# The head of a two-layer decoder trunk: input in four pieces, first weights in eight columns

## The chip, the cores and the metric

The kernel runs on one core of a Trainium2 chip. The metric is the device time of one execution in microseconds (us); three executions are timed, and their median counts. One execution was also recorded by the hardware profiler; all rows below are from it.

## What is computed

Two layers (DEPTH = 2) of a trunk over 256 tokens (SEQ) of 1024 features (D_MODEL), all in float32. Each layer is a half-step SwiGLU block, a mixer of three branches (short convolution, state-space, windowed attention), and a second half-step SwiGLU block, each behind a layer norm of the residual:

```python
def swiglu(x, w_gate, w_up, w_down):
    return (jax.nn.silu(x @ w_gate) * (x @ w_up)) @ w_down
...
    for l in range(DEPTH):
        x = layer_norm(ALPHA * x + 0.5 * swiglu(x, ffn1_w_gate[l], ffn1_w_up[l], ffn1_w_down[l]),
                       ln1_g[l], ln1_b[l])
...
```

The change touches only the first steps of the first `swiglu`: loading `x` and the first 256 columns of `ffn1_w_gate` and `ffn1_w_up`, and the product of the two.

## The kernel before

**Precision.** Each float32 matrix is split into two parts that TensorE multiplies: a high part (`w_hi`, `xT[:, c, 0]`), a cast by ScalarE, and a low part (`w_lo`, `xT[:, c, 1]`), the original less the high part, a subtraction by VectorE. A product is three matmuls: high by high (L566), high x by low w (L567), low x by high w (L568). A weight is usable for TensorE when it has landed, been cast and been subtracted.

**Chunks and slots.** Weights are loaded in chunks of 1 MB (`CHUNK` is 2048 numbers a partition) into three slots `raw[0]` to `raw[2]`, issued by SP in program order; `load` waits until the low part of the chunk three earlier is made (`lo_made`), which frees its slot. `w_hi` and `w_lo` have three slots as well, and the first chunk has tiles of its own, `first_w_hi` and `first_w_lo`.

**The hidden layer.** It is worked in 11 steps of 256 columns of gate and up. A step's two chunks hold the 1024 rows in eight blocks of 128, which the code and this text call columns c = 0 to 7; columns 4 to 7 come first. A chunk of the first layer's first block is counted here as it is loaded: the first (columns 4 to 7, slot 0), the second (columns 0 to 3, slot 1), the third and the fourth (the same for the second step, slots 2 and 0), then the fifth, the down weights of the first step (slot 1), and the sixth (slot 2). For each column and each of the two tiles of 128 tokens TensorE makes one product of three matmuls of 512 columns (`gate_up`).

**The head**, until the first step is done, is written out by hand for each engine, and no scheduler moves anything. SP loads x and the first two chunks in pieces of two columns: upper half of x for tile 0, columns 4 and 5, upper half for tile 1, columns 6 and 7, lower half of x for both tiles, columns 0 and 1, columns 2 and 3. `gate_up_of_input` on TensorE multiplies zeros until x lands (L629), transposes x into PSUM (L635), and makes the products; `turn_input` on ScalarE casts the transposed x (L1204) and the weights (L1212 to L1221), `turn_input` on VectorE subtracts (L1724, L1728, L1483).

**After the head.** TensorE goes on with the third chunk (`third_of_input`, 24 matmuls), transposes twelve small vectors that SP has loaded in two parts (`vectors`, L472 to L479 ahead of the down weights, L469 behind them), takes the fourth chunk (24 matmuls), and then accumulates the first down products (L589). These need the first step's hidden block: ScalarE's SiLU (L1095), VectorE's product and block transpose (L1500, L1508), a store to DRAM and a load back by SP (L364, L368), ScalarE's cast (L1106) and VectorE's low part (L1520). VectorE takes its work strictly in the written order: low part of the third chunk (L1750), hidden product and its transpose, a copy of two of the small vectors once all twelve have landed (`rows_of_vectors`, L1756), low part of the fourth chunk (L1471), of the fifth, and the hidden low part:

```python
                hidden(l, s0 + 1, 0)
                blocks_turned(l, s0 + 1)
                if l == 0 and f == 0:
                    rows_of_vectors()
                rest(l, k0 + 3)
```

## Time and profile before

| | us |
|---|---|
| median of three executions | 1085.61 |
| the three executions | 1084.34, 1085.61, 1086.91 |
| the profiled execution, its own time | 1085.02 |
| span of the profiled execution, first to last instruction | 1083.2 |
| TensorE busy in the span | 1074.1 |
| first product of the input | 7.36 |
| start of the third chunk's products | 20.09 |
| start of the first down accumulation (L589) | 31.88 |

Times inside the execution count from the first instruction. The span is 1.8 us shorter than the execution's own time. TensorE's busy time counts matmuls that overlap at their ends, so a start tells more than a share.

### The profile page before, as it was taken

Reading aid. Unit: us, or ns where it says so; the run is one execution under the profiler, and the core shown is the slowest. Engines: PE = TensorE matmul, PEld = TensorE weight load, DVE = VectorE, ACT = ScalarE, POOL = GpSimd, SP = SyncE. Lnnn points to the kernel's source line nnn. Section 1 sums busy time; section 2 is a strip of 40 time slices with the busy share of each in tenths; the row PEclk is TensorE's granted clock in tenths of the full one; section 3 lists DMA queues with packets and bytes.
Section 4 is the critical chain, followed back from the end, with each engine's and each line's share of the span. In section 5 each row is a group of like instructions: output and inputs, shape, how many; then the busy total and the mean of one; then the engine's idle time right before and its main releaser. Section 6 shows DMA issues by size and latency. Waiting matters only on the chain.

```text
span 1083.2 us, 14466 instructions
## 1 busy us (share of the span) xinstructions
PE 1074.1 (99%) x5293; PEld 888.2 (82%) x5293; DVE 772.2 (71%) x773; ACT 579.4 (53%) x641; POOL 134.4 (12%) x137
## 2 busy tenths in 40 slices
PE   9999999999999999999999999999999999999997
PEld 6888888898888788888888888888988888888886
DVE  5747557799979775555679575677999787755566
ACT  5646654768555544444457555547774546444441
POOL 1397000000000000000006970000000000000000
PEclk9999999999999999999999999999999999999999
DMA  8767778355566477767737777785455674777771
GB/s 284 246 207 250 263 246 235 111 180 173 172 186 203 156 263 233 233 221 259 255 120 246 240 237 233 247 203 165 147 165 157 194 269 134 235 240 234 234 244 39
DMA packets 192371, 226.38 MB, mean 209 GB/s; under 512 B 31541, under 2 KB 157129, under 8 KB 192329
## 3 DMA queue, kind: packets, MB, share of 16 engines
q1 hardware_dynamic: 192328, 225.83, 65.5%
q8 instruction: 26, 0.43, 0.2%
q14 instruction: 17, 0.13, 0.0%
HBM read 214.26 MB, written 11.53 MB: 208 GB/s over the span
## 4 chain that ended last, share of the span: by engine, by line
PE 97%; DMA 1%; DVE 1%; ACT 0%; SPq 0%; issue 0%; DVEq 0%; ACTq 0%
PE ps L589 25%; PE ps L566 19%; PE ps L568 18%; PE ps L567 18%; PE ps L549 2%; PE ps L990 1%; PE ps L992 1%; PE ps L991 1%; PE ps L537 1%; PE ps L538 1%; PE ps L539 1%; PE ps L551 1%; PE ps L604 1%; PE ps L920 1%; PE ps L697 0%; PE ps L696 0%
## 5 line engine op out<-in xcount | busy, mean ns | idle before, releaser
L1471 DVE TENSOR_TENSOR w_lo<-raw,w_hi 128x2048 fp32r<-128x2048 f32 x172 | 399.8, 2328 | 167.7 <-ACT w_hi L1074 167.0
L1074 ACT CAST w_hi<-raw 128x2048 fp32r<-128x2048 f32 x172 | 328.2, 1911 | 170.4 <-PE ps L589 81.0
L566 PE MATMUL ps<-w_hi,xT 128*128 128x512 f32 x848 | 331.8, 391 | 0.3 <-DVE w_lo L1483 0.2
L567 PE MATMUL ps<-w_lo,xT 128*128 128x512 f32 x848 | 330.1, 389 | 0.0
L568 PE MATMUL ps<-w_hi,xT 128*128 128x512 f32 x848 | 330.1, 389 | 0.0
L566 PEld LDWEIGHTS ps<-w_hi,xT 128*128 128x128 f32 x848 | 159.2, 188 | 35.9 <-issue 2.5
L568 PEld LDWEIGHTS ps<-w_hi,xT 128*128 128x128 f32 x848 | 159.2, 188 | 33.5
L567 PEld LDWEIGHTS ps<-w_lo,xT 128*128 128x128 f32 x848 | 159.2, 188 | 32.6
L589 PE MATMUL ps<-w_hi,rows_hi 128*128 128x512 f32 x396 | 126.7, 393 | 0.3 <-DVE rows_lo L1520 0.2
L589 PE MATMUL ps<-w_hi,rows_lo 128*128 128x512 f32 x396 | 125.4, 390 | 0.0
L589 PE MATMUL ps<-w_lo,rows_hi 128*128 128x512 f32 x396 | 125.4, 389 | 0.0
L1421 POOL TENSOR_TENSOR rstd<-veps,mhalf 128x1 f32<-128x1 f32 x12 | 8.6, 713 | 779.2 <-DVE veps L1604 779.2
L589 PEld LDWEIGHTS ps<-w_hi,rows_lo 128*128 128x128 f32 x396 | 74.3, 188 | 15.7
L589 PEld LDWEIGHTS ps<-w_hi,rows_hi 128*128 128x128 f32 x396 | 73.7, 188 | 16.3 <-issue 1.6
L589 PEld LDWEIGHTS ps<-w_lo,rows_hi 128*128 128x128 f32 x396 | 74.4, 188 | 15.2
L1095 ACT ACTIVATE act<-ps 128x512 f32<-128x512 f32 (+1 forms) x48 | 27.0, 562 | 88.9 <-PE ps L568 88.8
L1106 ACT CAST rows_hi<-qT 128x512 fp32r<-128x512 f32 x39 | 24.2, 621 | 84.0 <-DMA qT<-hid_dram 84.0
L1500 DVE TENSOR_TENSOR hid<-act,ps 128x512 f32<-128x512 f32 (+1 forms) x48 | 30.7, 640 | 47.6 <-ACT act L1095 47.2
L1520 DVE TENSOR_TENSOR rows_lo<-qT,rows_hi 128x512 fp32r<-128x512 f32 x39 | 30.1, 773 | 31.4 <-ACT rows_hi L1106 31.4
L1178 ACT ACTIVATE xTf<-ps,ln_cur 128x128 f32<-128x128 f32 x60 | 24.1, 451 | 45.9 <-PE ps L604 45.9
L549 PE MATMUL ps<-xT,w_hi 128*128 128x512 f32 x96 | 34.2, 400 | 0.0
L1446 POOL TENSOR_TENSOR rot_s<-tp 128x512 f32<-128x512 f32 (+6 forms) x18 | 31.7, 1760 | 1.4
(251 smaller groups left out, 1209.0 us busy)
## 6 DMA issues: line engine op xcount, KB each, us to landing
raw<-in_ffn_w_down SPq DMA_DIRECT2D x44, 1024.0 KB, 6.3
raw<-in_ffn_w_gate SPq DMA_DIRECT2D x86, 512.0 KB, 4.0
raw<-in_ffn_w_up SPq DMA_DIRECT2D x86, 512.0 KB, 5.2
raw<-in_w_in SPq DMA_DIRECT2D x30, 1024.0 KB, 5.1
hid_dram<-qT SPq DMA_DIRECT2D x160, 64.0 KB, 2.4
qT<-hid_dram SPq DMA_DIRECT2D x40, 256.0 KB, 2.6
raw<-in_w_out SPq DMA_DIRECT2D x8, 1024.0 KB, 4.8
raw<-in_w_in SPq DMA_DIRECT2D x8, 512.0 KB, 4.8
```

Of the source, the lines that this page charges most:

```text
L549: mm(ps[:, bank + m, :], h[:, c, n], xT[:, c, :, :].rearrange("p a t -> p (a t)"), start=i == 0, stop=False, skip_group_check=True)
L566: mm(o, xT[:, c, 0, tok], h, start=c == UPPER_FIRST[0], stop=False, skip_group_check=True)
L567: mm(o, xT[:, c, 0, tok], w, start=False, stop=False, skip_group_check=True)
L568: return mm(o, xT[:, c, 1, tok], h, start=False, stop=c == UPPER_FIRST[-1], skip_group_check=True)
L589: last = mm(acc[:, t, n, :], left[:, buf, c, tok], right[:, c, n * 512:n * 512 + 512], start=start and first and c == 0, stop=stop and lef ...
L1074: nc.scalar.copy(w_hi[s][:, :], raw[s][:, :]).then_inc(hi_made.sem, 1)
L1095: act_(act[:, tiles, :], ps[:, bank + tiles.start:bank + tiles.stop, 0:256], ACT.Silu).then_inc(silu_made.sem, 1)
L1106: nc.scalar.copy((spare_hi if spare else rows_hi[:, 0]).rearrange("p m (t a j) -> p (m t) a j", t=NT, a=4), hid_by_row).then_inc(h_hi.sem, 1)
L1446: tt(rot_s[:, tl, n:2 * n], t0, t1, ALU.add).then_inc(pool_chain, 1)
L1471: tt(w_lo[s][:, :], raw[s][:, :], f32(w_hi[s][:, :]), ALU.subtract).then_inc(lo_made.sem, 1)
L1500: tt(hid[:, :, :].rearrange("p m (t n) -> p t m n", t=NT)[:, tiles], act[:, tiles, :].rearrange("p t (m n) -> p t m n", m=2), ps[:, bank + ...
L1520: tt(lo.rearrange("p m (t a j) -> p (m t) a j", t=NT, a=4), hid_by_row, f32(hi).rearrange("p m (t a j) -> p (m t) a j", t=NT, a=4), ALU.su ...
```

## The change

The input is loaded in four pieces of two columns each: columns 4 and 5 for each tile by itself (128 KB each), then the pairs (6, 7), (0, 1) and (2, 3) for both tiles (256 KB each). Each of the eight columns of the first two chunks has two transfers of its own (128 KB each, gate and up) and a semaphore of its own; column 4 is issued from ScalarE's queue, the others by SP between the pieces of x. ScalarE and VectorE cast and subtract column by column. TensorE turns a pair two columns ahead of its products, makes the high products of column 4 for both tiles before the low ones, and multiplies seven blocks of zeros instead of eleven. The work that follows the head is not changed, nor is any result.

The core of the difference; casts and subtractions on ScalarE and VectorE go by the same order of columns, so ScalarE's list stands for both:

```diff
+        def first_column(c):
+
+            for i, w in enumerate((ffn1_w_gate, ffn1_w_up)):
+                yield paired(raw[c < 4])[:, c % 4, i * 256:i * 256 + 256], w[0, c * P:c * P + P, 0:256]
 ...
-            load_upper(0)
-            for dst, src in first_columns_of(4, 2, 0):
-                sp.dma_start(dst, src).then_inc(first_landed, 16)
-            load_upper(1)
+            def load_rows(t):
+                sp.dma_start(xtok[:, t, D // 2:D // 2 + 2 * P], x[0, t * P:t * P + P, D // 2:D // 2 + 2 * P]
+                             ).then_inc(x_upper[t], 16)
+
+            def load_pair(p):
+                n = slice(PAIRS[p][0] * P, PAIRS[p][1] * P + P)
+                sp.dma_start(xtok[:, :, n], x[0].rearrange("(t p) d -> p t d", p=P)[:, :, n]).then_inc(x_pair[p], 16)
+
+            def load_column(c):
+                for dst, src in first_column(c):
+                    sp.dma_start(dst, src).then_inc(column_landed[c], 16)
+
+            load_rows(0)
+            load_rows(1)
+            load_column(5)
 ...
                 if l == 0 and f == 0:
-                    load(l, k0, lambda r: first_columns_of(6, 2, 0))
-                    sp.dma_start(xtok[:, :, 0:D // 2], x[0].rearrange("(t p) d -> p t d", p=P)[:, :, 0:D // 2]
-                                 ).then_inc(x_lower, 16)
-                    for dst, src in first_columns_of(0, 2, 1):
-                        sp.dma_start(dst, src).then_inc(second_landed, 16)
-                    load(l, k0 + 1, lambda r: first_columns_of(2, 2, 1))
+                    load_pair(1)
+                    load_column(6)
+                    load(l, k0, lambda r: first_column(7))
+                    load_pair(2)
+                    load_column(0)
+                    load_column(1)
+                    load_pair(3)
+                    load_column(2)
+                    load(l, k0 + 1, lambda r: first_column(3))
 ...
                 pe.wait_ge(zero_made, 1)
-                zeros(6)
+                zeros(5)
                 pe.wait_ge(ident_made, 1)
-                pe.wait_ge(x_upper[0], 16)
-                turn(0, 1)
-                zeros(3)
-                pe.wait_ge(x_upper[1], 16)
-                turn(1, 1)
-                zeros(2)
-                pe.wait_ge(x_lo.sem, 2)
-                for c in (4, 5):
-                    pe.wait_ge(first_lo, c - 3)
-                    gate_up(first_w_hi, first_w_lo, 0, c, 0)
+                turn_rows(0)
+                zeros(1)
+                turn_rows(1)
+                zeros(1)
+                pe.wait_ge(first_hi, 1)
+                high_products(0)
+                high_products(1)
+                turn_pair(1)
+                pe.wait_ge(first_lo, 1)
+                low_products(0)
+                low_products(1)
+                pe.wait_ge(first_lo, 2)
+                both_tiles(5)
+                turn_pair(2)
                 pe.wait_ge(x_lo.sem, 4)
-                for c in (4, 5):
-                    gate_up(first_w_hi, first_w_lo, 1, c, 1)
-                pe.wait_ge(x_lower, 16)
-                turn(0, 0)
-                turn(1, 0)
                 pe.wait_ge(first_lo, 3)
-                for c in (6, 7):
-                    if c == 7:
-                        take(0, 0)
-                    for t in range(NT):
-                        last = gate_up(first_w_hi, first_w_lo, t, c, t)
-                last.then_inc(used.sem, 1)
+                both_tiles(6)
+                take(0, 0)
+                both_tiles(7).then_inc(used.sem, 1)
+                turn_pair(3)
+                pe.wait_ge(x_lo.sem, 6)
+                pe.wait_ge(first_lo, 4)
+                both_tiles(0)
                 pe.wait_ge(second_lo.sem, second_lo.at(0, 0))
-                for upper in range(2):
-                    if upper:
-                        take(0, 1)
-                    for t in range(NT):
-                        pe.wait_ge(x_lo.sem, 6 + 2 * t)
-                        for c in (2 * upper, 2 * upper + 1):
-                            last = gate_up(w_hi[0], w_lo[0], t, c, t)
-                last.then_inc(used.sem, 1)
+                both_tiles(1)
+                pe.wait_ge(x_lo.sem, 8)
+                pe.wait_ge(first_lo, 5)
+                both_tiles(2)
+                take(0, 1)
+                both_tiles(3).then_inc(used.sem, 1)
 ...
+                for dst, src in first_column(4):
+                    nc.scalar.dma_start(dst, src).then_inc(column_landed[4], 16)
                 sc_.wait_ge(zero_made, 1)
                 act_(warm[:, :], zero_b[:, 0:1], ACT.Silu)
-                cast(0, 1)
-                sc_.wait_ge(first_landed, 32)
-                for c in range(2):
-                    nc.scalar.copy(paired(first_w_hi)[:, c, :], paired(raw[0])[:, c, :]).then_inc(first_hi, 1)
-                cast(1, 1)
-                sc_.wait_ge(landed[0], LANDED[0])
-                nc.scalar.copy(paired(first_w_hi)[:, 2:4, :], paired(raw[0])[:, 2:4, :]).then_inc(hi_made.sem, 1)
-                cast(0, 0)
-                cast(1, 0)
-                sc_.wait_ge(second_landed, 32)
-                nc.scalar.copy(w_hi[0][:, 0:CHUNK // 2], raw[1][:, 0:CHUNK // 2]).then_inc(second_hi.sem, 1)
-                sc_.wait_ge(landed[1], LANDED[1])
-                nc.scalar.copy(w_hi[0][:, CHUNK // 2:CHUNK], raw[1][:, CHUNK // 2:CHUNK]).then_inc(hi_made.sem, 1)
+                rows_hi_(0)
+                column_hi(4, first_hi, column_landed[4], 32)
+                rows_hi_(1)
+                column_hi(5, first_hi, column_landed[5], 32)
+                pair_hi(1)
+                column_hi(6, first_hi, column_landed[6], 32)
+                column_hi(7, hi_made.sem, landed[0], LANDED[0])
+                pair_hi(2)
+                column_hi(0, first_hi, column_landed[0], 32)
+                column_hi(1, second_hi.sem, column_landed[1], 32)
+                pair_hi(3)
+                column_hi(2, first_hi, column_landed[2], 32)
+                column_hi(3, hi_made.sem, landed[1], LANDED[1])
```

TensorE, from the first matmul on, before (`zero_b` is the zeros, `ident,xtok` a transpose of x, `first_w_hi,xT` and `first_w_lo,xT` products of columns 4 to 7; waits are named by semaphore):

```order
L629 MATMUL ps<-zero_b 128x512 [waits zero_made]
L629 MATMUL ps<-zero_b 128x512 x5
L635 MATMUL ps<-ident,xtok 128x128 [waits x_upper0,ident_made]
L635 MATMUL ps<-ident,xtok 128x128 x3
L629 MATMUL ps<-zero_b 128x512 x3
L635 MATMUL ps<-ident,xtok 128x128 [waits x_upper1]
L635 MATMUL ps<-ident,xtok 128x128 x3
L629 MATMUL ps<-zero_b 128x512 x2
L566 MATMUL ps<-first_w_hi,xT 128x512 [waits first_lo,x_lo]
L567 MATMUL ps<-first_w_lo,xT 128x512
L568 MATMUL ps<-first_w_hi,xT 128x512
L566 MATMUL ps<-first_w_hi,xT 128x512 [waits first_lo]
```

TensorE at the same place in the changed kernel:

```order
L638 MATMUL ps<-zero_b 128x512 [waits zero_made]
L638 MATMUL ps<-zero_b 128x512 x4
L644 MATMUL ps<-ident,xtok 128x128 [waits x_upper0,ident_made]
L644 MATMUL ps<-ident,xtok 128x128
L638 MATMUL ps<-zero_b 128x512
L644 MATMUL ps<-ident,xtok 128x128 [waits x_upper1]
L644 MATMUL ps<-ident,xtok 128x128
L638 MATMUL ps<-zero_b 128x512
L668 MATMUL ps<-first_w_hi,xT 128x512 [waits x_hi,first_hi]
L668 MATMUL ps<-first_w_hi,xT 128x512 [waits x_hi]
L654 MATMUL ps<-ident,xtok 128x128 [waits x_pair1]
L654 MATMUL ps<-ident,xtok 128x128 x3
```

Four of eleven blocks of zeros are gone, the first products (L668) wait for the high parts alone, and the transposes of pair (6, 7), which were half of the two blocks of four at the front, stand behind these products and ahead of the low ones.

SP, its twelve issues from the first chunk's first to the third chunk's (the two rows `128x4x256`), before:

```order
L328 DMA raw<-in_ffn_w_gate 128x2x256
L328 DMA raw<-in_ffn_w_up 128x2x256
L324 DMA xtok<-in_x 128x512
L338 DMA raw<-in_ffn_w_gate 128x2x256
L338 DMA raw<-in_ffn_w_up 128x2x256
L375 DMA xtok<-in_x 128x2x512
L378 DMA raw<-in_ffn_w_gate 128x2x256
L378 DMA raw<-in_ffn_w_up 128x2x256
L338 DMA raw<-in_ffn_w_gate 128x2x256
L338 DMA raw<-in_ffn_w_up 128x2x256
L338 DMA raw<-in_ffn_w_gate 128x4x256
L338 DMA raw<-in_ffn_w_up 128x4x256
```

SP in the changed kernel, the last twelve issues up to the third chunk:

```order
L327 DMA xtok<-in_x 128x2x256
L331 DMA raw<-in_ffn_w_gate 128x256
L331 DMA raw<-in_ffn_w_up 128x256
L331 DMA raw<-in_ffn_w_gate 128x256
L331 DMA raw<-in_ffn_w_up 128x256
L327 DMA xtok<-in_x 128x2x256
L331 DMA raw<-in_ffn_w_gate 128x256
L331 DMA raw<-in_ffn_w_up 128x256
L344 DMA raw<-in_ffn_w_gate 128x256
L344 DMA raw<-in_ffn_w_up 128x256
L344 DMA raw<-in_ffn_w_gate 128x4x256
L344 DMA raw<-in_ffn_w_up 128x4x256
```

Pieces of one column (`128x256`) stand where pieces of two (`128x2x256`) stood, and the third chunk comes after eight more issues of SP than before.

## Rows read from the trace of the kernel before

**Rows 1.** The page: busy time of each engine, share of the span, instructions

```profile
...
PE 1074.1 (99%) x5293; PEld 888.2 (82%) x5293; DVE 772.2 (71%) x773; ACT 579.4 (53%) x641; POOL 134.4 (12%) x137
...
```

**Rows 2.** TensorE's waits, whole span: waited for, total us, times, longest

```profile
...
PE ps L635 <- DMA xtok<-in_x: 0.4, 1, 0.4
PE ps L589 <- DVE rows_lo L1520: 0.2, 1, 0.2
...
```

**Rows 3.** Stretches of the head: length, busy time by engine, clock, DMA share, GB/s

```profile
...
0.00:2.00 2.00, 0.68 (x2) 0.29 (x3) 0.00 (x0) 1.26 (x1) 1.22 (x8) 1.00 0.08 15
2.00:5.00 3.00, 3.00 (x10) 1.58 (x9) 0.00 (x0) 0.23 (x2) 2.57 (x7) 1.00 0.95 318
5.00:10.00 5.00, 4.58 (x20) 2.88 (x19) 2.76 (x5) 3.26 (x5) 0.63 (x2) 1.00 0.96 313
10.00:15.00 5.00, 4.81 (x25) 3.50 (x24) 4.11 (x6) 3.08 (x4) 0.00 (x0) 1.00 1.10 359
15.00:20.00 5.00, 5.00 (x24) 4.13 (x23) 3.11 (x3) 2.00 (x2) 0.00 (x0) 1.00 1.08 365
...
```

**Rows 4.** TensorE in order of time: start, duration, instruction, idle before

```profile
...
1.32 2.74 PE L629 MATMUL ps<-zero_b 128*128 128x512 bf16 x6 [1.32 <-POOL zero_b L1401]
...
4.71 1.49 PE L629 MATMUL ps<-zero_b 128*128 128x512 bf16 x3
6.62 0.66 PE L635 MATMUL ps<-ident,xtok 128*128 128x128 f32 x4 [0.42 <-DMA xtok<-in_x]
...
7.36 0.59 PE L566 MATMUL ps<-first_w_hi,xT 128*128 128x512 f32 x1
...
10.45 1.09 PE L635 MATMUL ps<-ident,xtok 128*128 128x128 f32 x8
...
14.53 0.50 PE L566 MATMUL ps<-w_hi,xT 128*128 128x512 f32 x1 [0.19 <-DVE w_lo L1483]
...
20.09 0.39 PE L566 MATMUL ps<-w_hi,xT 128*128 128x512 f32 x1
...
25.92 0.50 PE L566 MATMUL ps<-w_hi,xT 128*128 128x512 f32 x1
...
31.88 0.70 PE L589 MATMUL ps<-w_hi,rows_hi 128*128 128x512 f32 x2 [0.22 <-DVE rows_lo L1520]
...
```

**Rows 5.** ScalarE's casts of the first weights in order of time

```profile
...
5.50 1.14 ACT L1212 CAST first_w_hi<-raw 128x512 fp32r<-128x512 f32 x2
...
8.74 1.05 ACT L1215 CAST first_w_hi<-raw 128x1024 fp32r<-128x1024 f32 x1 [0.79 <-DMA raw<-in_ffn_w_up]
...
13.44 1.05 ACT L1221 CAST w_hi<-raw 128x1024 fp32r<-128x1024 f32 x1 [0.22 <-DMA raw<-in_ffn_w_up]
16.45 1.05 ACT L1134 CAST w_hi<-raw 128x1024 fp32r<-128x1024 f32 x1 [1.96 <-DMA raw<-in_ffn_w_up]
```

**Rows 6.** VectorE in order of time, to the first accumulation

```profile
...
6.32 1.28 DVE L1728 TENSOR_TENSOR first_w_lo<-raw,first_w_hi 128x512 fp32r<-128x512 f32 x2
...
21.64 0.71 DVE L1508 STREAM_TRANSPOSE qT<-hid 128x512 f32<-128x512 f32 x1
23.25 0.29 DVE L1756 COPY tp<-tp 16x64 f32<-16x64 f32 x2 [0.90 <-DMA tp<-in_ln_b]
23.57 4.49 DVE L1471 TENSOR_TENSOR w_lo<-raw,w_hi 128x2048 fp32r<-128x2048 f32 x2
31.04 0.69 DVE L1520 TENSOR_TENSOR rows_lo<-qT,rows_hi 128x512 fp32r<-128x512 f32 x1 [2.97 <-ACT rows_hi L1106]
```

**Rows 7.** SP's issues of DMAs in order of time: start, time to issue

```profile
...
0.75 0.39 SPq L324 DMA_DIRECT2D xtok<-in_x  x1
...
7.15 0.43 SPq L338 DMA_DIRECT2D raw<-in_ffn_w_gate  x1
...
15.84 0.40 SPq L338 DMA_DIRECT2D raw<-in_ffn_w_down  x1
...
18.63 0.42 SPq L469 DMA_DIRECT2D tp<-in_ln_b  x1
```

114 lines of the change are left out of this document (72 added, 42 removed).

## The prediction

> **What bounds the kernel now.** I read the page's shares first: TensorE is busy for 99% of the span [rows 1]. A change pays only where it starts TensorE's real work sooner or removes a wait of TensorE. The list of TensorE's own waits has four lines for the whole span; one is the wait for the first zeros, one of 0.2 us is the wait that ends at 14.53 [rows 4], and the other two are in [rows 2]. All lie before 32 us. What this change can move is thus the time at which the first accumulation of the down projection (L589) starts, 31.88 us [rows 4]; behind it TensorE runs on, and whatever is won or lost there stays to the end.
>
> Next, the head by stretches [rows 3]. The reader should watch what the DMA moves: next to nothing until 2 us, 318 and 313 GB/s until 10 us, then 359 and 365 at a share of 1.10 and 1.08. From 10 to 20 us the DMA has no room left, and what is issued lands when the bytes ahead of it are through. Places in this stream can be read off (MB of 1024 KB): the second piece of x (1.0 MB of the stream) lands at 6.6, where TensorE's transposes had waited for it [rows 4]; columns 6 and 7 (1.5 MB) at 8.7 and columns 2 and 3 (3.0 MB) at 13.4, where ScalarE's casts had waited [rows 5]. The third chunk (4.0 MB) lands at 16.4 [rows 5]: 3.0 us a MB.
>
> TensorE's own sequence [rows 4]: zeros from 1.32, transposes at 6.62, first product at 7.36, a wait for the lower half of x until 10.45, a wait for VectorE until 14.53, then 24 products in 5.56 us (0.232 each) until the third chunk's begin at 20.09. After these 24 and two small transposes it starts the fourth chunk at 25.92.
>
> The last view is VectorE's [rows 6], and it decides my forecast. VectorE is idle for 0.90 us until 23.25, when the last of twelve small vectors, a layer-norm shift, has landed. It then makes two copies (0.29 us) and, from 23.57, subtracts the fourth chunk and the one after (4.49 us for two, 2.25 each): 23.57 + 2.25 = 25.82, and TensorE starts at 25.92. So the fourth chunk starts 2.67 us after the vectors land, however early TensorE is done with the third. SP had issued the last of these vectors at 18.63 [rows 7]; they stand in the stream behind the 1 MB of the down weights, issued at 15.84.
>
> **The change, part by part.**
>
> Input in four pieces and columns alone: the same 3 MB of x and first weights are loaded before the third chunk. Column 4 goes through ScalarE's own queue; SP's DMAs ahead of the third chunk rise from 11 to 19. An issue takes SP 0.465 us whatever its size (15.84 to 18.63 are six of them, one of 1 MB and the others of 8 KB [rows 7]). Eight more are 3.7 us, so the third chunk is issued at about 10.9, not 7.15 [rows 7]. By then the stream has moved 2.8 of the 3.1 million bytes ahead of it (3 us at 318 GB/s, 5 at 313, 0.9 at 359 [rows 3]) and has 0.8 us of work left. From the first issue at 0.75 [rows 7] to the first real traffic at 2.0 [rows 3] it took 1.2 us. So the queue can run dry for some 0.4 to 0.5 us there: 128 KB every 0.465 us is 282 GB/s, under the 359 of the full stream. I take nothing, since most of SP's issues come earlier than the stream needs them, and 0.5 us as the upper end.
>
> A rule of the Trainium skill bears on this. The row: with pieces of 256 and 512 KB the stream moved 359 GB/s, and in the next stretch, with the 1 MB load in it, 365 [rows 3]. By the row the size costs nothing while the queue is full. The page "DMA: Bandwidth & Descriptors", section "Bandwidth", of the Trainium skill asks for batches of 1 MiB and gives 138 GB/s at 64 KB and 341 at 1 MB; 128 KB would by interpolation be about 190 GB/s (an estimate from that page), the 3 MB would take 16.6 us, and the last column would land near 18.5.
>
> The front of TensorE: five zeros for six, two transposes for four, then one zero, two more transposes, one zero. Six zeros take 2.74 us [rows 4], so five end near 3.6, the transposes near 4.3. ScalarE then copies 256 columns of x (estimate 0.36 us, from 0.57 for 512 and 1.05 for 1024 [rows 5]) and casts column 4 (0.57): the first product starts near 5.6 instead of 7.36. These two high products are at the lower clock, as the zeros from 4.71 still are (1.49 us for three [rows 4]).
>
> Then each step in its order, with transfers by their place in the stream: pair (6, 7) of x ends at 1.0 MB, 6.6 as before; four transposes 0.55 (half of 1.09 for eight [rows 4]): 7.15. Four low products: 8.1. Column 5: 9.5. Pair (0, 1) ends at 1.75 MB, 9.6; transposed at 10.15. Columns 6 and 7, twelve products: 12.95. Pair (2, 3) landed at 11.9, transposed at 13.5. Columns 0 to 3, 24 products: 19.05. So the head ends **1.0 us earlier** than 20.09. If the pieces land as soon as they are issued, two waits of 0.15 us and one of 0.1 go too: 1.4 earlier.
>
> Does anything else become late? ScalarE has eight column casts of 0.57, three pairs like a column and two halves of 0.36: 7.0 us. VectorE has eight columns at 0.64 [rows 6] and five pieces of x: 7.8 us. Both fit in 13 us. The tightest is the end: pair (2, 3) is transposed at 13.5, and behind it in order stand columns 2 and 3; ScalarE ends them at 15.3, VectorE at 16.1 to 16.3. TensorE wants column 3 at 17.65, so it is covered by 1.4 us. But SP's load of the down weights waits for just this subtraction to free slot 1. It is issued at about 16.4 instead of 15.84, and the last vector at 19.2 instead of 18.63.
>
> Now the sum. TensorE ends the third chunk at 19.05 + 5.56 and two small transposes, about 24.9. The fourth chunk is held by the vectors: landed at 23.25 if the stream decides (same bytes ahead), at 23.8 if the issue does. With 2.67 us behind them the fourth chunk starts at **25.9 to 26.5**: a new wait of 1.0 to 1.6 us swallows the head's gain. Its 24 products end at 31.5 to 32.1.
>
> The other input of L589 is the hidden block. VectorE ended turning it at 22.35, and its low part starts at 31.04 [rows 6], 8.7 us later, nearly all of it a store and a load of the stream. SiLU comes 1.0 us sooner now, but the low part of the third chunk (cast from 16.45 [rows 5]) still holds VectorE until 19.9, so the block is turned near 21.4. If the store is issued sooner and lands sooner, L589's input is ready up to 0.9 us sooner; if it queues behind the sixth chunk, not at all. So L589 starts between 31.55 (31.5 plus the step between them) and 32.1: **-0.3 to +0.2 us**; I take -0.1, nearer to the stream deciding, since the share there is 1.08 [rows 3].
>
> The profiled execution took 1085.02 us (span 1083.2 and 1.8 around it), 0.59 below the median of the runs shown, 1085.61. On the median: **1085.5 us**.
>
> **Rivals.**
>
> (a) The gain gets through. The stream moves 318 and 313 GB/s before 10 us and 359 after [rows 3]; two queues and small first pieces could fill it at once. At 359 from 2.0 on it would win back 41 GB/s for 3 us and 46 for 5: 353 KB, 1.0 us. The vectors then land at 22.25, the fourth chunk starts when the third is done, 24.9, and L589 follows the hidden block: 0.9 to 1.0 earlier, 1084.6. Against it: the first issue stays at 0.75, and SP's own rate is lower than 313.
>
> (b) The other side: the queue runs dry between the columns and the third chunk, and the late free slot adds to it. The third chunk lands 0.5 later, the vectors at 24.3 (0.5 and 0.55 after 23.25), the fourth chunk starts at 27.0, L589 at 32.6: +0.7, 1086.3. It decides from the point where the third chunk is issued after 10.5. It would cost over 2.2 us only if the pieces moved at less than two thirds of their rate before 10 us, so that the vectors landed 2.3 us late; of the rows none shows that, and I give it 0.03 of (b)'s chance.
> By the Trainium skill's page on DMA, named above, it would be worse still: the last column at 18.5, the vectors 5 us later, about 1090 (an estimate from that page).
>
> (c) TensorE's clock. The zeros at 4.71 run at the lower of the two levels, the products from 7.36 at the upper [rows 4]; the fillers fall from eleven to seven and useful work is broken by waits. If the upper level came only at pair (0, 1), 9.6, seven products would take 0.43 in place of 0.232: 1.4 us, of which the 1.0 us of slack hides most; with the later SiLU, +0.4: 1086.0. The page "TensorE: Matmul & The Clock Gate" of the Trainium skill, Part 1, says that the throttled state is the default and activity releases it; by that rule fewer fillers speak against this change.
>
> (d) The pieces land no sooner than the halves did, and the head ends at 20.0: then nothing moves, 1085.6.
>
> **How the numbers follow.** Forecast 0.52, (d) 0.12, (a) 0.18, (b) 0.12, (c) 0.06. 0.2% is 2.2 us, about what a measurement of this kernel can tell from no change; the three runs alone span 2.6. No case gets there by its central value. Beyond it I leave 0.07 on the fast side (the tail of (a), should both waits before 32 us fall) and 0.06 on the slow side (the tail of (b), and mishaps that I have not priced). The range takes in (a) and (b) and, to either side, the 0.6 by which the profiled execution stands off the median: 1084.0 to 1087.0.
>
> **What would show it.** First product near 5.6, third chunk's begin near 19.0: the head is as worked out. VectorE idle for about 2 us before the two small copies, and a wait of TensorE over 1 us at the fourth chunk: the vectors hold it. L589 at 31.5 to 32.1. Wrong if the vectors land more than 0.8 us off 23.25, if TensorE starts the fourth chunk before 25.3, or if a later wait appears in TensorE's list.

## The result

The changed kernel is slower: 1088.3 us median (22 executions, 1086.25 to 1091.41) against 1085.8 of the kernel before beside it; ratio 1.0024, 95% interval 1.0015 to 1.0033, that is 1.6 to 3.6 us. Its profiled execution has a span of 1088.8, 5.6 above that of the kernel before, with TensorE busy for 1074.5 of it, as in [rows 1]. TensorE's list of waits answers to [rows 2]; its columns are what was waited for, total us, times, longest:

```profile
PE ps L789 <- DVE hid L1548: 3.5, 2, 1.8
PE ps L638 <- POOL zero_b L1449: 1.3, 1, 1.3
PE ps L575 <- DVE w_lo L1519: 1.2, 1, 1.2
PE ps L644 <- DMA xtok<-in_x: 0.7, 1, 0.7
PE ps L575 <- DVE w_lo L1806: 0.4, 1, 0.4
```

Two kinds are new. The waits on `w_lo` stand in the head: L1806 is the third chunk, L1519 the fourth. The 3.5 us on `hid` are two waits far behind it, at the ends of layer 1's two FFN blocks. The head first; TensorE in order of time, to be held against [rows 4]:

```profile
4.38 0.66 PE L644 MATMUL ps<-ident,xtok 128*128 128x128 f32 x2 [0.75 <-DMA xtok<-in_x]
...
6.02 1.22 PE L668 MATMUL ps<-first_w_hi,xT 128*128 128x512 f32 x2
7.04 1.05 PE L654 MATMUL ps<-ident,xtok 128*128 128x128 f32 x4
...
13.56 0.60 PE L654 MATMUL ps<-ident,xtok 128*128 128x128 f32 x4
...
20.07 0.50 PE L575 MATMUL ps<-w_hi,xT 128*128 128x512 f32 x1 [0.41 <-DVE w_lo L1806]
...
27.22 0.50 PE L575 MATMUL ps<-w_hi,xT 128*128 128x512 f32 x1 [1.25 <-DVE w_lo L1519]
...
32.80 0.61 PE L598 MATMUL ps<-w_hi,rows_hi 128*128 128x512 f32 x2
...
716.79 0.44 PE L789 MATMUL ps<-ident,hid 128*128 128x128 f32 x2 [1.78 <-DVE hid L1548]
```

The first product comes 1.3 us earlier, but the third chunk begins where it began before, the fourth 1.30 later and the first down accumulation (L598 now) 0.92 later. The stretches, as in [rows 3], say what happened to the stream:

```profile
2.00:5.00 3.00, 2.25 (x7) 0.84 (x6) 0.00 (x0) 1.16 (x2) 2.57 (x7) 1.00 0.90 288
5.00:10.00 5.00, 5.00 (x20) 3.75 (x19) 3.16 (x6) 3.37 (x7) 0.64 (x2) 1.00 0.96 316
10.00:15.00 5.00, 5.00 (x28) 4.08 (x27) 2.73 (x6) 2.38 (x5) 0.00 (x0) 1.00 0.98 285
15.00:20.00 5.00, 4.66 (x21) 3.51 (x19) 3.04 (x5) 3.17 (x5) 0.00 (x0) 1.00 1.01 344
```

From 10 to 15 us it moves 285 GB/s at a share of 0.98, where 359 at 1.10 was moved before. The third chunk lands at 17.70, where ScalarE's cast had waited 1.83 us for it, 1.25 later than in [rows 5]:

```profile
17.70 1.05 ACT L1172 CAST w_hi<-raw 128x1024 fp32r<-128x1024 f32 x1 [1.83 <-DMA raw<-in_ffn_w_up]
```

VectorE, as in [rows 6]:

```profile
15.54 1.28 DVE L1784 TENSOR_TENSOR w_lo<-raw,w_hi 128x512 fp32r<-128x512 f32 x2
18.79 2.36 DVE L1806 TENSOR_TENSOR w_lo<-raw,w_hi 128x1024 fp32r<-128x1024 f32 x2 [1.96 <-ACT w_hi L1172]
...
24.56 0.29 DVE L1812 COPY tp<-tp 16x64 f32<-16x64 f32 x2 [2.07 <-DMA tp<-in_ln_b]
24.88 4.49 DVE L1519 TENSOR_TENSOR w_lo<-raw,w_hi 128x2048 fp32r<-128x2048 f32 x2
31.14 0.69 DVE L1568 TENSOR_TENSOR rows_lo<-qT,rows_hi 128x512 fp32r<-128x512 f32 x1 [1.76 <-ACT rows_hi L1144]
```

The vectors land at 24.56, 1.31 later than before; TensorE's fourth chunk follows 2.66 behind them. The hidden rows are split at 31.14, only 0.10 later than before, and no longer decide. SP's issues, as in [rows 7], with the end of layer 1's first FFN below:

```profile
10.01 0.38 SPq L344 DMA_DIRECT2D raw<-in_ffn_w_gate  x1
...
12.39 2.53 SPq L481 DMA_DIRECT2D tp<-in_ssm_log_dt  x1
...
16.82 0.30 SPq L488 DMA_DIRECT2D tp<-in_ssm_d  x1
17.23 0.40 SPq L344 DMA_DIRECT2D raw<-in_ffn_w_down  x1
...
20.02 0.42 SPq L478 DMA_DIRECT2D tp<-in_ln_b  x1
...
697.62 0.38 SPq L344 DMA_DIRECT2D raw<-in_ffn_w_down  x1
700.82 2.45 SPq L370 DMA_DIRECT2D hid_dram<-qT  x4
706.48 0.34 SPq L374 DMA_DIRECT2D qT<-hid_dram  x1
706.93 0.95 SPq L344 DMA_DIRECT2D raw<-in_w_in  x2
```

The down weights' slot is free at 16.82 (15.54 + 1.28 above). SP is still at its small vectors then, the last of which it issues from 16.82 to 17.12, and comes to the down weights at 17.23. At 700.82 SP issues the last hidden block's store and waits until 706.48 for it, 5.66 us; only then it issues the next stage's weights. In the kernel before the same place took 4.01:

```profile
699.18 2.68 SPq L364 DMA_DIRECT2D hid_dram<-qT  x4
703.19 0.34 SPq L368 DMA_DIRECT2D qT<-hid_dram  x1
703.64 0.99 SPq L338 DMA_DIRECT2D raw<-in_w_in  x2
```

What that costs stands on ScalarE: the cast of the next stage's first chunk (L1128) waits for its transfer, SiLU (L1133) stands behind the cast, and TensorE's transposes of the hidden block at 716.79 behind SiLU.

```profile
714.10 1.90 ACT L1128 CAST kv_w_hi<-raw 128x2048 fp32r<-128x2048 f32 x1 [2.52 <-DMA raw<-in_w_in]
715.90 0.38 ACT L1133 ACTIVATE act<-ps 128x256 f32<-128x256 f32 x1
```

### The profile page after: what moved, and what is told of

The parts are those of the page before. It is cut to its first block, busy times and chain, and to the rows that moved or that the text cites. A ratio compares the mean times of both kernels' runs of the same rounds, so it can differ in the third digit from the quotient of the medians.

```text
span 1088.8 us, 14475 instructions
## 1 busy us (share of the span) xinstructions
PE 1074.5 (99%) x5289; PEld 888.0 (82%) x5289; DVE 771.4 (71%) x776; ACT 579.5 (53%) x645; POOL 137.1 (13%) x137
## 4 chain that ended last, share of the span: by engine, by line
PE 86%; DVE 4%; DMA 4%; SPq 3%; ACT 1%; issue 1%; DVEq 0%; POOL 0%; ACTq 0%
PE ps L598 21%; PE ps L575 16%; PE ps L576 16%; PE ps L577 16%; PE ps L558 2%; DVE w_lo L1519 2%; DMA hid_dram<-qT 1%; PE ps L1030 1%; PE ps L1028 1%; PE ps L1029 1%; PE ps L546 1%; PE ps L547 1%; PE ps L548 1%; PE ps L560 1%; DMA raw<-in_ffn_w_up 1%; PE ps L613 1%
## 5 line engine op out<-in xcount | busy, mean ns | idle before, releaser
L1519 DVE TENSOR_TENSOR w_lo<-raw,w_hi 128x2048 fp32r<-128x2048 f32 x172 | 399.5, 2327 | 164.5 <-ACT w_hi L1112 163.6
L598 PE MATMUL ps<-w_hi,rows_hi 128*128 128x512 f32 x396 | 127.0, 394 | 0.2
L598 PE MATMUL ps<-w_lo,rows_hi 128*128 128x512 f32 x396 | 125.4, 390 | 0.0
L598 PE MATMUL ps<-w_hi,rows_lo 128*128 128x512 f32 x396 | 125.3, 390 | 0.0
L598 PEld LDWEIGHTS ps<-w_hi,rows_lo 128*128 128x128 f32 x396 | 74.3, 188 | 15.8
L598 PEld LDWEIGHTS ps<-w_hi,rows_hi 128*128 128x128 f32 x396 | 73.6, 188 | 16.6 <-issue 1.9
L598 PEld LDWEIGHTS ps<-w_lo,rows_hi 128*128 128x128 f32 x396 | 74.4, 188 | 15.3
L1133 ACT ACTIVATE act<-ps 128x512 f32<-128x512 f32 (+1 forms) x48 | 26.8, 561 | 81.7 <-PE ps L577 81.3
L1484 POOL TENSOR_TENSOR tp<-rot_c 128x512 f32<-128x512 f32 (+6 forms) x18 | 24.4, 1353 | 68.4 <-DVE rot_s L1879 67.1
```

The costliest lines, as they stand in the source:

```text
L598: last = mm(acc[:, t, n, :], left[:, buf, c, tok], right[:, c, n * 512:n * 512 + 512], start=start and first and c == 0, stop=stop and lef ...
L1133: act_(act[:, tiles, :], ps[:, bank + tiles.start:bank + tiles.stop, 0:256], ACT.Silu).then_inc(silu_made.sem, 1)
L1484: tt(t0, c, cn, ALU.mult).then_inc(pool_chain, 1)
L1519: tt(w_lo[s][:, :], raw[s][:, :], f32(w_hi[s][:, :]), ALU.subtract).then_inc(lo_made.sem, 1)
```

## The experiments

Eighteen runs. Head times are from one profiled execution each: when the third chunk has landed and ScalarE's cast can take it, when VectorE copies the small vectors, and when the first down accumulation begins.

| run | median us | ratio to before, interval | third chunk | vectors | accumulation |
|---|---|---|---|---|---|
| a_col4_sp | 1089.58 | 1.0037 (1.0024 to 1.0050) | 18.77 | 25.68 | 33.93 |
| b_act_queue | 1088.66 | 1.0034 (1.0022 to 1.0047) | 16.11 | 23.93 | 32.74 |
| c_vectors_later | 1091.71 | 1.0046 (1.0032 to 1.0060) | 17.96 | 25.09 | 32.63 |
| d_hidden_first | 1096.84 | 1.0109 (1.0094 to 1.0123) | 17.71 | 24.99 | 33.27 |
| e_extra_transfer | 1086.58 | 1.0002 (0.9989 to 1.0015) | 15.91 | 22.89 | 31.15 |
| f_lag | 1085.86 | 0.9996 (0.9987 to 1.0005) | 15.78 | 23.08 | 31.41 |
| g_pair_act | 1087.69 | 1.0017 (1.0005 to 1.0028) | 17.42 | 24.35 | 32.61 |
| h_after_again | 1088.07 | 1.0023 (1.0008 to 1.0039) | 17.36 | 24.30 | 32.99 |
| i_before_norms_earlier | 1092.81 | 1.0062 (1.0049 to 1.0075) | 15.92 | 22.68 | 31.11 |
| j_after_norms_earlier | 1094.60 | 1.0071 (1.0050 to 1.0091) | 17.72 | 24.46 | 32.72 |
| k_before_second_queue | 1087.01 | 1.0009 (0.9996 to 1.0021) | 16.18 | 23.37 | 31.75 |
| l_three_on_act | 1096.43 | 1.0086 (1.0073 to 1.0099) | 15.77 | 23.07 | 33.18 |
| m_before_norms_eighth | 1084.76 | 0.9983 (0.9970 to 0.9996) | 16.06 | 23.23 | 31.46 |
| n_after_norms_eighth | 1086.90 | 1.0006 (0.9994 to 1.0017) | 18.03 | 25.20 | 33.47 |
| o_column_pairs | 1090.63 | 1.0035 (1.0019 to 1.0052) | 16.97 | 25.52 | 34.97 |
| p_eighth_vectors_later | 1084.62 | 0.9988 (0.9979 to 0.9996) | 16.55 | 25.19 | 32.13 |
| q_eighth_three_on_act | 1087.01 | 1.0004 (0.9994 to 1.0015) | 16.21 | 24.33 | 33.29 |
| r_eighth_again | 1084.97 | 0.9994 (0.9986 to 1.0003) | 16.14 | 23.05 | 31.36 |

**First four: the second queue, the vectors, the order at an FFN's end.** In a, `load_column(4)` goes from ScalarE to SP:

```diff
-                for dst, src in first_column(4):
-                    nc.scalar.dma_start(dst, src).then_inc(column_landed[4], 16)
...
             load_rows(0)
+            load_column(4)
```

> Column 4's two transfers go back from ScalarE's queue to SP's, behind the first x piece; nothing else differs from the changed kernel. Theory Q (the second queue, in use once at the start, makes later stores land late: the last hidden store of layer 1's FFNs 4.1 to 4.3 us against 2.3 to 2.6): the waits of 1.7 to 1.8 us on hid near 717 and 1067 us vanish and the time falls to about 1086.5, only the head's +0.9 being left. Theory H (the head alone: SP's longer list of issues makes the third chunk, the vectors and the fourth chunk late) with later waits that differ from execution to execution for another reason: SP has two issues more (0.93 us) ahead of everything, vectors land at 25 to 25.5, the fourth chunk begins 27.6 to 28.1, and the time stays at 1088 to 1089.5.

The head went as theory H says, a little beyond its bounds (fourth chunk 28.35): 1.1 us more than the changed kernel at each mark. Waits on `hid` remained, 0.7 us at 182 and 0.6 at 1066, with no second queue in use.

In b, the kernel before gets one transfer on ScalarE's queue:

```diff
-            load_upper(1)
...
+                nc.scalar.dma_start(xtok[:, 1, D // 2:D], x[0, P:2 * P, D // 2:D]).then_inc(x_upper[1], 16)
```

> The kernel before, with one transfer only (the second x tile's upper half, 256 KB) issued on ScalarE's queue. Theory Q: the later stores now land late as in the changed kernel, waits of 1.5 to 2 us on hid appear at one or two FFN ends, and the time rises from 1085.7 to 1087.5 to 1089. Theory H: the x piece lands a little sooner, SP's list is one issue shorter (0.465 us), the vectors land at 22.8 to 23.2 and the time is 1085.0 to 1085.8.

By its time theory Q held, and its profile has 1.7 us of waits on `hid`; but the marks show another reason as well: TensorE waited 1.33 us for that x piece, and the down weights were issued at 17.19, so that the accumulation began at 32.74. It doesn't tell Q and H apart; k does.

In c, VectorE's `rows_of_vectors()` goes behind `rest(l, k0 + 3)`, TensorE's two transposes behind `half(0, 0)`:

> The changed kernel, with VectorE's copies of the landed vectors moved behind the low halves of the fourth chunk, and TensorE's two transposes of them behind the fourth chunk's products. Theory H: the wait of 1.25 us at 27.22 goes, the fourth chunk begins at 25.9 to 26.1 and the first down accumulation at 31.3 to 31.6 (hidden halves are ready at 31.14) against 32.80, so 1.2 to 1.5 us are won: about 1087.0, and 1085.3 in an execution without the later waits. Rival V (the fourth chunk waits for its own transfer or for its cast, not for the vectors): it begins at 27.0 to 27.2 all the same and the time stays at 1088.3.

The wait at the fourth chunk went, so rival V falls, but the accumulation came only at 32.63: now it waited 0.96 us for the hidden rows, split at 31.79 here. My expectation had taken their 31.14 of one execution as fixed. The profiled execution's 1092.63 has another reason, a wait of 3.5 us on `hid` at 718.65. Why the median is 3.4 us above the changed kernel's is not shown.

In d, ScalarE and VectorE split the next stage's first chunk behind the last SiLUs and hidden products:

```diff
-                if following:
-                    split_first(*following)
                 silu(l, s0 + STEPS, (half_used.sem, half_used.at(l, f + 1)), 4, slice(0, 1))
...
+                    split_first(*following)
                     split_halves(*following)
```

> The changed kernel, with ScalarE's cast of the next stage's first chunk put behind the two SiLUs at an FFN's end, and VectorE's split of it behind both tiles' hidden products. Theory L (the waits on hid near 717 and 1067 us come from this order: the cast waits for a transfer that SP issues only after the last hidden store has landed, and SiLU stands behind the cast): the waits on hid go, whether or not the stores land late, and the time falls by 2 to 4 us in an execution that had them: median 1085.8 to 1086.8, spread under 2 us. Rival S (something else makes TensorE lose there, or the split now comes late for the next stage's first products): the same 1.5 to 2 us appear as a wait for the first chunk's high or low halves, and the time stays at 1088 to 1089.

The waits on `hid` fell to one of 0.9, and three others came, as rival S says, though at another place: the low part of the last hidden tile now stands behind those splits and is late at three FFN ends. Of d's waits:

```profile
PE ps L598 <- DVE rows_lo L1574: 6.1, 3, 2.0
PE ps L575 <- DVE w_lo L1518: 1.7, 1, 1.7
```

**Second four: is it a place in the queue, a shift in time, or chance?** In e the kernel before gets one idle transfer, in f two idle products, in g the second x piece moves to ScalarE's queue, and h is the changed kernel again:

```diff
+                        sp.dma_start(spare_in[:, :], attn_sinks[0:1].to_broadcast([P, HEADS])).then_inc(spare_landed, 16)
...
+                    for _ in range(2):
+                        mm(ps[:, 6, :], zero_b[:, 0:P], zero_b[:, :], start=True, stop=True, skip_group_check=True)
...
-                    load_pair(1)
...
+                nc.scalar.dma_start(xtok[:, :, n], x[0].rearrange("(t p) d -> p t d", p=P)[:, :, n]).then_inc(x_pair[1], 16)
```

> The kernel before, with one more transfer that nothing reads: 128 rows of 64 bytes, issued by SP behind layer 0's small state vectors, long after the head; TensorE's order and all its waits are as before. Theory R (where a transfer's packets stand in the queue since the start decides which later transfers have a straggler, so that any change in the number of packets ahead moves the stragglers onto other transfers): waits of 0.5 to 2 us on hid appear at one or more FFN ends, the last hidden stores of the FFNs land in 3 to 5 us somewhere, and the time is 1087 to 1090. Theory G (a shift of TensorE's clock time by some tenths of a us is what brings the later waits): nothing shifts, 1085.5 to 1086.0.

> The kernel before, with two products of zeros more on TensorE between the third and the fourth chunk (0.45 us); no transfer is changed in size, number or order. Theory R: only the 0.45 us show, 1086.0 to 1086.4. Theory G: the later waits come as in the changed kernel, 1087.5 to 1089.

> The changed kernel, with the second x piece (columns 6 and 7, 256 rows) issued by ScalarE behind column 4, so that SP has one issue less (0.465 us) ahead of the third chunk and its queue carries 288 packets fewer than in the changed kernel. Theory H (the head): third chunk issued 9.55, vectors at 24.0, fourth chunk 26.7, first down accumulation 32.3; 0.5 us won over the changed kernel: 1087.5 to 1088.2 if the later waits stay as they are. Theory R: the later waits move by themselves, so the time may be anything from 1085.5 (none) to 1091, and the FFN ends' stores land otherwise than the changed kernel's 1.8, 3.0, 4.3 and 4.1 us.

> The changed kernel once more, for a second profiled execution of the same program. Theory R in its strict form (the place in the queue alone decides): the last hidden stores of the four FFNs land in about 1.8, 3.0, 4.3 and 4.1 us again, and the waits on hid stand near 717 and 1067 us again, 1.5 to 2 us each. Rival P (stragglers fall by chance in each execution, and the kernels differ in how much a straggler costs): they stand at other places, the sum of the waits differs by more than 1 us. Time 1087.5 to 1089.5 by either.

The medians of e and f are those of the kernel before: R and G both fall, although e's profile has 1.4 us of waits on `hid` and f's 2.3. In h the last stores landed after 4.7, 1.8, 4.3 and 4.0 us, not 1.8, 3.0, 4.3 and 4.1, and a wait of 1.07 stood at 181: rival P is right in that stragglers fall differently in each execution, though the sum of h's waits came out as before:

```profile
PE ps L789 <- DVE hid L1548: 3.6, 3, 1.8
```

g won 0.4 us at the accumulation against h, about its one issue, and 0.4 in the median, which their scatter does not tell from none.

**Third four: the burst at an FFN's end.** Ahead of the last hidden store SP issues, in 10 us, down weights, the norm's gain and shift (512 KB each), down weights again. In i (on the kernel before), j (on the changed one) and l the norm loads go to the loop's middle; k is the kernel before with one small idle transfer on ScalarE's queue; l also moves the second x piece and column 6 to ScalarE's queue.

```diff
                 after_steps()
+                before_last()
                 with sp.Fori(5, STEPS) as i:
                     step(i)
-                before_last()
```

> The kernel before, with the two 512 KB loads of the norm's gain and shift issued in the middle of each FFN (behind the fifth step's loads) instead of 9 us ahead of the last hidden store. Theory F (the late waits at FFN ends come from the burst there: down weights, gain, shift, down weights, hidden store, 3.3 MB in 10 us, where one straggling packet stream of 2 us holds the last store up): the last stores land in 1.7 to 2.0 us, no wait on hid over 0.3 us at an FFN's end, the spread narrows to under 2 us and the median is 1084 to 1085.5. Rival M (the burst matters little, or the loads now disturb the loop's middle): 1085.5 to 1087.

> The same edit on the changed kernel: what is left between it and the run on the kernel before is the head's own share, free of the waits at FFN ends. Theory F with a head of about +1.0 us: 1085 to 1086.5, 0.7 to 1.3 us above the run beside it. Rival (the late waits make up nothing of the +2.5 us, the head costs it all): 2.0 to 3.0 us above the run beside it.

> The kernel before, with one transfer of 128 rows of 64 bytes that nothing reads, issued by ScalarE at about 5 us while ScalarE waits for the first rows; SP's queue and TensorE's order are as before. Theory Q (the second queue in use makes later stores late): waits on hid of 1 to 2 us at the FFN ends, 1087 to 1089. Without Q: 1085.7 to 1086.3.

> The changed kernel with the norm loads earlier as in the runs beside it, and with column 4, the second x piece and column 6 all issued by ScalarE (SP has three issues fewer, 1.4 us, ahead of the third chunk). Theory H (SP's list of issues is what costs the head its gain): third chunk issued at 8.6 to 9.0, vectors at 23.0 to 23.6, fourth chunk 25.7 to 26.2, first down accumulation 31.4 to 31.9: 1.0 us under the run of the changed kernel beside it, level with or 0.3 under that of the kernel before. Rival B (the stream of small pieces is slower by itself): third chunk lands at 17.5 to 18 all the same, vectors at 24.3 to 24.8, no gain.

At the FFN ends theory F held: the last stores landed in 1.7 to 2.5 us and the waits on `hid` were gone in i and 0.5 us in all in j. But rival M took the time: behind the fourth step of each layer's first FFN the hidden rows came late, near 83 and 620 us. TensorE's waits for them in i, whose profiled execution was its fastest (1087.90), so that the list shows less than the median lost:

```profile
PE ps L589 <- DVE rows_lo L1520: 3.5, 2, 2.2
```

And in j:

```profile
PE ps L598 <- DVE rows_lo L1568: 6.2, 2, 3.6
```

k is not distinguishable from the kernel before, so the second queue alone costs nothing that shows. In l the stream was full again with the same 128 KB pieces, as its stretches show:

```profile
5.00:10.00 5.00, 4.64 (x21) 2.96 (x20) 4.00 (x7) 2.94 (x6) 0.62 (x2) 1.00 1.06 353
10.00:15.00 5.00, 5.00 (x27) 4.15 (x26) 2.53 (x5) 2.90 (x6) 0.00 (x0) 1.00 1.10 348
```

The third chunk landed at 15.77 and the fourth began at 25.74: the marks of theory H, not of rival B. Yet the accumulation began at 33.18, behind a wait of 1.72 us for the hidden rows. In SP's rows of l the block's store, issued at 21.24, was through only when its load back was issued:

```profile
21.24 3.25 SPq L370 DMA_DIRECT2D hid_dram<-qT  x4
29.02 0.34 SPq L374 DMA_DIRECT2D qT<-hid_dram  x1
```

That is 7.8 us, against 5.3 in the kernel before (22.38 to 27.72); why it took longer was not traced.

**Fourth: the burst moved where there is room.** m and n issue the norm loads ahead of the eighth step; o is the changed kernel with pairs of columns in one transfer, none on ScalarE's queue.

```diff
-                with sp.Fori(5, STEPS) as i:
+                with sp.Fori(5, 8) as i:
                     step(i)
                 before_last()
+                with sp.Fori(8, STEPS) as i:
+                    step(i)
...
-                yield paired(raw[c < 4])[:, c % 4, i * 256:i * 256 + 256], w[0, c * P:c * P + P, 0:256]
+                yield (paired(raw[c < 4])[:, c % 4:c % 4 + 2, i * 256:i * 256 + 256],
+                       w[0].rearrange("(c p) n -> p c n", p=P)[:, c:c + 2, 0:256])
```

> The kernel before, with the norm's two 512 KB loads issued ahead of each FFN's eighth step, in the part of the loop where the hidden stores land in 1.8 us, instead of at its end or behind the fourth step. Theory F (the burst at an FFN's end is what turns a straggler into a wait of TensorE): no wait on hid at the FFN ends and none in the middle either, so the time is at or under the kernel before: 1084.5 to 1086, spread under 2.5 us. Rival: moving them costs as much in the middle again, as behind the fourth step (waits of 1 to 4 us on the hidden rows): 1088 to 1093.

> The same edit on the changed kernel: what stands between it and the run beside it is the head's share alone. Theory H+F (1.4 to 1.5 us of the loss arise in the first 33 us, the rest at the FFN ends): 1086 to 1087.5, 1.2 to 1.8 us above the run beside it. If the head gave the whole loss: 2.3 to 2.8 above it; if the head's loss is caught up again by later slack: 0 to 0.6 above it.

> The changed kernel's pieces of x and its order of computing, but the first weights in pairs of columns as before (256 KB transfers, 13 issues on SP ahead of the third chunk instead of 20, none on ScalarE's queue). Theory H1 (the eight single columns are what costs: SP's issues and the slower stream): third chunk issued at 8.0 to 8.6 and landed at 15.9 to 16.5, vectors by 23.3, fourth chunk 25.7 to 26.0, first down accumulation 31.0 to 31.6 as in runs of the kernel before: 1085.5 to 1086.8. Rival H2 (the x pieces of 512-byte to 1 KB rows, or the order of computing, cost it): first down accumulation at 32.5 to 33 all the same, 1087.5 to 1089.

Theory F holds: TensorE's list in m has no wait behind 33 us,

```profile
PE ps L631 <- POOL zero_b L1403: 1.3, 1, 1.3
PE ps L568 <- DVE w_lo L1473: 0.5, 1, 0.5
PE ps L568 <- DVE w_lo L1485: 0.2, 1, 0.2
```

and that of n has the head's, 0.3 us on the hidden rows at 568, and 0.6 us on `hid` in one place:

```profile
PE ps L577 <- DVE w_lo L1521: 1.6, 1, 1.6
...
PE ps L791 <- DVE hid L1550: 0.6, 1, 0.6
```

n stands 2.1 us above m; drawing at random from the twelve executions of each gives 1.4 to 3.2 for 95% of the draws. The head therefore gives most of the loss; whether all of it (2.3 to 2.8) or what H+F asked for (1.2 to 1.8), the two don't tell. o fell short on both accounts: the third chunk was issued at 8.0 and landed at 16.97, 0.7 earlier than in the changed kernel, but the second rows of x stood behind two 256 KB pieces and TensorE waited 2.34 us for them; the first columns' slots came free later, the down weights were issued at 18.57, and the accumulation began at 34.97. It says that the larger pieces don't go with this order, not which part of the change costs the head. Its stream did keep up, with all on SP's queue: 350 GB/s from 10 to 15 us.

**Last: repair of the head, and whether m stands.** p is m with c's edit; q is n with l's two transfers on ScalarE's queue; r is m again.

> The kernel before with the norm loads ahead of each FFN's eighth step, and with VectorE's copies of the small vectors behind the low halves of the fourth chunk and TensorE's two transposes of them behind its products. If the vectors hold the fourth chunk in the old head too (0.47 us of waiting at 25.89 in the run without this edit), 0.2 to 0.5 us are won: 1084.3 to 1084.7. Rival (the hidden rows, stored, loaded and split, hold the first down accumulation as soon as the vectors don't): it begins at 31.1 to 31.6 as before, and the time is that of the run beside it.

> The changed kernel with the norm loads ahead of each FFN's eighth step, and column 4, the second x piece and column 6 issued by ScalarE. Theory H (SP's list of issues starves the stream between 8 and 15 us; with three transfers moved the third chunk lands at 15.8, 1.9 us earlier than in the changed kernel): fourth chunk at 25.7 to 26.1, first down accumulation at 31.2 to 32.2, and 0.8 to 1.6 us won over the changed kernel with the same norm loads (1086.9): 1085.3 to 1086.2. Rival (the hidden block's store, issued into the fuller stream, lands as late as 29 us each time and takes the gain): first down accumulation at 33, 1086.9 to 1087.5.

> The kernel before with the norm loads ahead of each FFN's eighth step, once more and beside the two others on one chip. Theory F: under the kernel before again, by 0.5 to 1.8 us, with no wait on hid over 0.3 us at the FFN ends. If the first measurement was chance: within 0.3 us of the kernel before.

q's rival was right: the third chunk landed 1.8 earlier than in n, but the hidden store was through at 29.02 as in l, and the median is n's. Theory H's fourth chunk at 25.7 to 26.1 failed too (27.00), since VectorE freed the down weights' slot only at 17.37, and SP issued them at 17.46; VectorE in q:

```profile
16.09 1.28 DVE L1788 TENSOR_TENSOR w_lo<-raw,w_hi 128x512 fp32r<-128x512 f32 x2
...
24.33 0.29 DVE L1816 COPY tp<-tp 16x64 f32<-16x64 f32 x2 [2.07 <-DMA tp<-in_ln_b]
```

The head of l is the same program, and in its execution the slot was free at 16.30 (15.02 + 1.28); the vectors came that much earlier:

```profile
15.02 1.28 DVE L1786 TENSOR_TENSOR w_lo<-raw,w_hi 128x512 fp32r<-128x512 f32 x2
...
23.07 0.28 DVE L1814 COPY tp<-tp 16x64 f32<-16x64 f32 x2 [1.86 <-DMA tp<-in_ln_b]
```

p's rival was right too: with the vectors out of the way TensorE waited 0.70 us for the hidden rows, and the accumulation began at 32.13, later than in m and r. m, r and p stand 0.8 to 1.3 us under the kernel before (r's interval takes in no change), with no wait on `hid`; they are the fastest kernels of the study.

## Why the prediction was wrong

The forecast was no change, 1085.5; it came out 2.5 us slower, just past the 0.2% that I had given 0.06. Its path was the right one, by way of the vectors and the fourth chunk; three sizes on it failed: the front, the stream, whose dry queue it put at nothing, and the issue of the down weights. The time that rival (b) gives the accumulation came near, but not by its own condition: the third chunk was to be issued after 10.5 and was issued at 10.01.

**The front** is the first size that failed, by 0.6 us. The first product came at 6.02 for 5.6. The four transposes of pair (6, 7), which I had put at 0.55 us and ended at 7.15, began at 7.04 and took 1.05 (the four at 13.56 took 0.60), and the low products followed only at 7.75. Pair (2, 3), which I had turned by 13.5, began to be turned at 13.56. The third chunk could have begun at 19.66 (20.07 less its wait), not 19.05: 0.4 us won, not 1.0.

**The stream** is the second. I took nothing for a dry queue, 0.5 us as the upper end. The third chunk landed 1.25 late, and a whole 1.6 by all runs: 15.8 to 16.6 in the kernel before, e, f, i, k, m, p and r, whose loads up to there are the old ones, 17.4 to 18.0 in the changed kernel, c, d, h, j and n (medians 16.1 and 17.7). The dry queue gives the smaller part of it. I had worked out that 128 KB every 0.465 us is 282 GB/s and set it aside; from 7 to 11 us, when the pieces were under way, the stream moved 286. With that the last of the eight columns landed at 13.3 to 14.1 instead of 12.8 to 13.5 (medians 13.5 and 13.1), some 0.4 us late.

The larger part came behind it. From the last column's landing the third chunk took 3.0 us in every run with the old loads, and 3.6 to 4.6 in the changed kernel, c, d, h, j and n, although SP was through with the issues of the third and the fourth chunk by 12.5. In these runs single packets of 1 KB were held up: between 12 and 16 us 4 to 11 of them took more than 0.3 us, the longest 0.9 to 1.8, where in the runs with the old loads none took over 0.07. What held them is not shown. l and q tie it to SP's list: with the same pieces, but three transfers more issued by ScalarE, no packet took over 0.07, the chunk took 3.0 us, and the stretch from 10 to 15 moved 348 GB/s. With one transfer moved, in g, it was still there (5.0 us for the chunk). As to the rule from the page "DMA: Bandwidth & Descriptors", section "Bandwidth", of the Trainium skill: the trace of the changed kernel agrees with its sign and not with its size, 286 GB/s against 190 by the estimate from that page, and l does not agree with it, since there the stretch from 5 to 10, with pieces of the same size, moved 353.

**The free slot and SP's list** are the third, and by them the vectors were late. I had the slot at 16.1 to 16.3, it was 16.82, the front's 0.6 us again. Where SP stood ready it issued the down weights 0.09 us behind the slot (15.84 in the kernel before, 17.46 in q). Here it did not: held for 2.53 us by the issue of one small vector, it came to them at 17.23, where the slot alone would have given 16.9 and I had 16.4. In d, h, j and n too its list ended 0.2 to 0.9 us behind the slot. The last vector was issued at 20.02, not 19.2, and the vectors landed at 24.56, outside my 23.25 to 23.8. By the medians of the groups that the next paragraph uses the down weights are issued 1.4 us later (17.0 for 15.7) and the vectors copied 1.4 later (24.6 for 23.1), so the third chunk's own delay adds next to nothing to the vectors. q, where the stream is repaired and the slot is late, has them at 24.33; l, with the slot at 16.30, at 23.07.

**The chain of 2.67 us** from the vectors to the fourth chunk held (24.56 to 27.22): accumulation at 32.6 by (b), 32.80 measured. By the medians of two groups, the kernel before, e, i, k, m, r and the changed kernel, d, h, j, n (f left out for its idle products), it is 31.4 and 33.0, 1.6 us. The execution of the kernel before that I worked from, 31.88, was the latest of its group. With SP's list longer or shorter the time goes the same way: 33.93 in a, two issues more, and 32.61 in g, one less, lie to either side of the second group's 32.7 to 33.5. But no run of the changed head brought it back to 31.4: 32.63 in c, 33.18 in l, 33.29 in q, each behind a wait for the hidden rows (0.96, 1.72 and 0.52 us).

**"Behind it TensorE runs on"** had one execution behind it, and the changed kernel's has 3.5 us of waits on `hid`. A kernel with no later wait in its trace can be close to having some: in the last burst of each FFN the hidden store stands behind 3 MB, and one late landing makes TensorE wait. Moving the norm loads out of it takes these waits, or most of them, from both kernels (m, r, p: none; n, q: 0.6 to 0.7), 1.3 and 0.8 us from the median before (m, r). But it takes about as much from the changed kernel, so that the difference of the two stays, 2.1 us for 2.5. That these waits have a part in the loss is therefore not shown. Nor do the profiles part the two heads by them: 1.2 to 4.5 us in the changed kernel, a, c, g and h, 0 to 2.3 in the kernel before, b, e, f and k. Place in the queue, shift in time and the second queue were each tried and fell; what moves them from execution to execution was not traced. Of the 2.5 us the head gives 1.6 by the traces and 2.1 by m against n; the rest lies within the interval, and stays open.

**The other rivals.** (a) had against it just what happened, that SP's rate is below the stream's. (c) came true in small: the products follow one another every 0.23 us only from 8.21 on, where in the kernel before they did from 7.78, and the slow transposes at 7.04 are part of the front's 0.6 us; by pair (0, 1) it was over. The granted clock is 1.00 in every stretch of the head, before [rows 3] and after, so the lower level that the prediction read from the durations does not stand in these rows. (d) ends on no change and is out.

## What to carry to other kernels

Cutting a load into pieces adds issues, and an engine that issues one every 0.465 us feeds only its piece size by that time: work out that rate against the stream's, over the whole list of issues, before calling the queue full. Small transfers behind them count as well: one that holds the issuing engine holds every load behind it. When several chains hang on one DMA queue, follow each to the engine that needs it: here vectors, free slot and hidden block lay within 1 us of one another, and each repair handed the wait to the next. And look in a trace for stages that have no wait but little room: a burst ahead of a store that something waits for is worth spreading, even where one execution shows no loss.

## What the runs showed of the hardware that was not expected

The same program, profiled twice, had its four last hidden stores land after 1.8, 3.0, 4.3, 4.1 and after 4.7, 1.8, 4.3, 4.0 us. An issue's length is not fixed: that of the same small vector held SP for 2.53 us in the changed kernel, 1.37 in m and 0.82 in o. It goes with the slow packets of 1 KB between 12 and 16 us: the eight profiles that have them (the changed kernel, a, c, d, g, h, j, n) show an issue of 2.1 to 3.1 us and 3.6 to 5.0 us from the last column's landing to the third chunk's, the other twelve 0.5 to 1.4 and 3.0. Which of these brings on the others is not shown. Pieces of 128 KB moved at 353 GB/s once ScalarE issued five of the transfers (l, 5 to 10 us).
